# Feature-major queries, gates and branches, interleaved keys and values, and a ring of six

### What is the reference?

```
u = rms_norm(x, norm_mix)                      # 512 x 2048
q, k, v, qi, ki, wi, s_in, g_a, g_b = split(u @ w_in)
y_a = sparse_attention(...)                    # index scores relu(qi.ki) weighed by wi, the top 128 of 512 keys,
                                               # softmax over them with a T5 bias
y_b = s5_branch(s_in, ...)                     # complex diagonal recurrence, gelu, glu
z = sigmoid(g_a) * (y_a @ w_branch_a) + sigmoid(g_b) * (y_b @ w_branch_b)
x = x + z @ w_out
x = x + cross_attention(rms_norm(x), rms_norm(mem), w_cross_q, w_cross_kv, w_cross_o)
x = x + conv_ffn(rms_norm(x), w_up, conv_w, conv_b, w_down)
out = rms_norm(x)
```

### What was edited?

The q, ga, gb, wa and wb products become feature-major (`feature_unit`): 64 columns of the weights are the stationary operand and the 66 rows of the window move, in 32 matmuls for a unit; the outputs are features by rows, in three banks of six, six and four blocks. The window is multiplied by the row norm once. The s product comes first; units of keys stand between those of q, units of values between those of ga. The gates' sigmoids, the queries and the merge are kept by features, so wo has no transposes ahead of it. The ring has six places instead of eight, the state-space area six instead of five, and later weights are no longer loaded among those of m. The quarters of the state-space scan are placed anew: `states` runs eight scans of 128 with starting values, the turning tables move from GpSimd to VectorE, and the last two quarters, with gelu, lie in the memory product. GpSimd takes every second low part of m.

```diff
-RING = 8
+RING = 6
...
-          + [("wa", WIDE)] * HEADS + [("glu", WIDE)] + [("wb", WIDE)] * SB + [("wo", WIDE)] * KD
-          + [("cq", WIDE)] * 4 + [("co", WIDE)] * XH + [("up", WIDE)] * (UP_PASSES * KD + KD // 2) + [("down", WIDE)] * FB)
-AT, COUNT, SIZES, OFFSETS = {}, {}, [], []
+STREAM = [("s", SPLIT)] * (KD // 2)
+for _ in range(KD // 2):
+    STREAM += [("keys", 2 * KEYS), ("q", WIDE), ("q", WIDE)]
+for _ in range(KD // 2):
+    STREAM += [("values", 2 * KVH * P), ("ga", WIDE), ("ga", WIDE)]
+STREAM += ([("gb", WIDE)] * KD + [("m", SPLIT)] * KD
+           + [("wa", WIDE)] * HEADS + [("glu", WIDE)] + [("wb", WIDE)] * SB + [("wo", WIDE)] * KD
+           + [("cq", WIDE)] * 4 + [("co", WIDE)] * XH + [("up", WIDE)] * (UP_PASSES * KD + KD // 2) + [("down", WIDE)] * FB)
+UNITS, SIZES, OFFSETS = {}, [], []
...
+
+S5_SLOTS, LATE_SLOTS, MEM_SLOTS = 6, 3, 2
...
-        return range(RING + 1 if u >= AT["q"] + RING else RING)
+    if u < AT["m"]:
+        return range(RING + 1 if u >= END["values"] + RING else RING)
...
-_next = END["m"] + AHEAD
-LOADS += list(range(AT["m"] + MEM_RING, AT["m"] + MIXED))
-for _u in range(AT["m"] + MIXED, END["m"]):
-    LOADS += [_u, _next]
-    _next += 1
 LOADS += [u for u in range(RING, len(STREAM)) if u not in LOADS]
...
+POOL_LOWS = UNITS["m"][1::2]
+DVE_LOWS = [u for u in SPLITS if u not in POOL_LOWS]
...
+        s_bank = bank[0:4]
+        keys_bank, q_bank = [bank[4], bank[5], bank[3]], [bank[2], bank[1], bank[0]]
+        values_bank, ga_bank = [bank[4], bank[5]], [bank[3], bank[2], bank[1]]
+        gb_bank = [bank[0], bank[4], bank[5]]
+        mk_bank, mv_bank = [bank[3], bank[2]], [bank[1], bank[0]]
+        wa_bank, glu_bank, wb_bank = [bank[4], bank[5], bank[3]], bank[2], [bank[1], bank[0], bank[2]]
...
+            def feature_unit(name, k, rhs, banks, ready=lambda j: None):
+
+                units = len(UNITS[name])
+                w = need(UNITS[name][k])
+                for j, blocks in enumerate(PARTS):
+                    if k == 0:
+                        ready(j)
+                    for b in blocks:
+                        at = (b - blocks.start) * WIN
+                        for h in range(2):
+                            c = b * P + h * HALF_P
+                            ins = mm(banks[j][h * HALF_P:(h + 1) * HALF_P, at:at + WIN], w[:, c:c + HALF_P], rhs(k),
+                                     k == 0 and b == blocks.start, k == units - 1 and b == blocks.stop - 1)
+                    if k == units - 1 and j < len(PARTS) - 1:
+                        ins.then_inc(sem(f"{name}_set"), 1)
+                ins.then_inc(sem("units_done"), 1)
+
+            def window_at(k):
+                return window[:, k, :]
...
+            def keys_unit(u):
+
+                w = need_parts(UNITS["keys"][u])
+                for j, at in enumerate(KEYS_AT):
+                    if u == 0 and j == 2:
+                        pe.wait_ge(sem("s_kept"), 1)
+                    for i in range(2):
+                        k, c = 2 * u + i, i * KEYS + at
+                        ins = three(keys_bank[j][:, :], [a[:, c:c + P] for a in w], [a[:, k, :] for a in (x_hi, x_lo)],
+                                    k == 0, k == KD - 1)
+                ins.then_inc(sem("units_done"), 1)
+
...
+            pe.wait_ge(sem("ones_set"), 1)
             for u in range(KD // 2):
                 w = need_parts(AT["s"] + u)
                 for i in range(2):
                     k = 2 * u + i
+                    pe.wait_ge(sem("x_lo_done"), k + 1)
                     for j in range(QT):
-                        if k == 0 and free[j]:
-                            pe.wait_ge(sem(free[j][0]), free[j][1])
...
-            run("q", AT["q"], KD, 1, T, window_set, left, ready=q_ready,
-                side={0: [s5_turn(0)], 1: [turn_s, s5_past(0)], 2: [s5_drive(0)], 3: [turn_wi], 12: [s5_out(0)],
-                      13: [s5_turn(1)], 15: [s5_past(1)]})
...
-            run("ga", AT["ga"], KD, 1, T, window_set, right,
-                side={2: [s5_drive(1)], 6: idx[0:2], 7: idx[2:4], 8: [s5_out(1), s5_turn(2)], 9: [s5_past(2)] + idx[4:6],
-                      10: idx[6:8], 11: idx[8:10], 12: idx[10:12], 13: [s5_drive(2), add_heads]})
...
-            run("gb", AT["gb"], KD, 1, T, window_set, left,
-                side={1: [s5_out(2), s5_turn(3)], 2: [s5_past(3)], 8: [s5_drive(3)], 9: [spread_mask(0), spread_mask(1)],
-                      10: [spread_mask(2)], 12: [logits(0), logits(1)], 14: [s5_out(3), turn_prob(0), logits(2)],
-                      15: [turn_prob(1)]})
...
+            q_jobs = {0: [turn_s, turn_b], 6: [s5_turn(0)], 7: [s5_past(0)], 8: [s5_drive(0)], 9: [s5_turn(1)], 13: [s5_past(1)]}
+            for k in range(KD):
+                if k % 2 == 0:
+                    keys_unit(k // 2)
+                feature_unit("q", k, window_at, q_bank, q_ready)
+                for job in q_jobs.get(k, ()):
+                    job()
+
...
+            ga_jobs = {0: [turn_wi, s5_out(0), s5_turn(2)], 1: [s5_drive(1)] + idx[0:2], 2: idx[2:5], 3: idx[5:8], 4: idx[8:11],
+                       5: idx[11:12] + [add_heads], 6: [s5_past(2)], 9: [s5_out(1), s5_turn(3)], 10: [s5_drive(2)],
+                       13: [s5_past(3)]}
+            for k in range(KD):
+                if k % 2 == 0:
+                    values_unit(k // 2)
+                feature_unit("ga", k, window_at, ga_bank, ga_ready)
+                for job in ga_jobs.get(k, ()):
+                    job()
+
...
+            gb_jobs = {0: [turn_values], 7: [spread_mask(0), spread_mask(1)], 8: [spread_mask(2)], 10: [logits(0), logits(1)],
+                       13: [turn_prob(0), logits(2)], 14: [turn_prob(1)]}
+            for k in range(KD):
+                feature_unit("gb", k, window_at, gb_bank, gb_ready)
+                for job in gb_jobs.get(k, ()):
+                    job()
 
...
-                    9: [logits(5)], 10: [turn_prob(4)], 11: [weigh(3)], 13: [turn_prob(5)], 15: [weigh(4)],
-                    18: [weigh(5)], 26: [mem_norms]}
-            for s in range(SETS):
-                pe.wait_ge(sem("gate_a_done"), s + 1)
+                    8: [s5_out(2)], 9: [logits(5)], 10: [turn_prob(4), s5_drive(3)], 11: [weigh(3)], 13: [turn_prob(5)],
+                    15: [weigh(4)], 18: [weigh(5)], 22: [s5_out(3)], 26: [mem_norms]}
...
-            run("wa", AT["wa"], HEADS, 1, T, lambda s, k: ya[:, s, k * S:(k + 1) * S], right, ready=wa_ready)
...
+            for k in range(HEADS):
+                feature_unit("wa", k, lambda i: ya[:, i, :], wa_bank, wa_ready)
...
-            run("wb", AT["wb"], SB, 1, T, lambda s, k: y[:, k, START[s]:START[s] + S], left)
+            pe.wait_ge(sem("mem_values"), MT)
+            for k in range(SB):
+                feature_unit("wb", k, lambda i: y[:, i, :], wb_bank)
...
-            run("wo", AT["wo"], KD, 1, T, lambda s, k: act_z[:, s, k, :], right, ready=turned_rows("z", rows, "merged", 0))
+            pe.wait_ge(sem("merged"), len(PARTS))
+            run("wo", AT["wo"], KD, 1, T, lambda s, k: sig_b[:, k, START[s]:START[s] + S], right)
...
+            mult(window[:, :, :], window[:, :, :], norm[:, FIRST:T].unsqueeze(1).to_broadcast([P, KD, WIN])).then_inc(
+                sem("window_ready"), 1)
+            split_low(UNITS["keys"][2])
...
+            def states(q, between=lambda: None):
+
+                for n in range(2):
+                    copied(dve, f"drive{q}{n}")
+                go(mult(s1, sin, im))
+                go(mult(s2, sin, re))
+                gone()
+                go(mult(re, cos, re))
+                go(mult(im, cos, im))
+                gone()
+                go(plus(re, re, s1))
+                go(minus(im, im, s2))
+                gone()
+                between()
+                dve.wait_ge(sem("past_done"), q + 1)
+                for j in range(SB):
+                    mag = s5p[:, 18, SB * j + q:SB * j + q + 1].to_broadcast([P, P])
+                    for n, (z, w) in enumerate(((s1, re), (s2, im))):
+                        go(nc.vector.tensor_tensor_scan(z[:, j, :], mag, w[:, j, :], state[:, q % 2, n, j:j + 1], ALU.mult, ALU.add))
+                gone()
+                w = slice(P - WIN, P)
+                c, s, zr, zi = cos[:, :, w], sin[:, :, w], s1[:, :, w], s2[:, :, w]
+                xr, xi, t1, t2 = xs[:, 0, :, :], xs[:, 1, :, :], re[:, :, 0:WIN], im[:, :, 0:WIN]
+                go(mult(xr, c, zr))
+                go(mult(t1, s, zi))
+                go(mult(xi, s, zr))
+                go(mult(t2, c, zi))
+                gone()
+                go(minus(xr, xr, t1))
+                nc.vector.scalar_tensor_tensor(out=xi, in0=xi, scalar=-1.0, in1=t2, op0=ALU.mult, op1=ALU.subtract).then_inc(
+                    sem("states_ready"), 1)
+                gone()
...
+
+            def keep_keys():
+
+                used(dve, "keys")
+                w = slice(ID, ID + IH)
```

(181 more changed lines are left out.)

542 lines of the change are left out of this document (224 added, 318 removed).

### What did one profiled run look like?

The page is one execution under the profiler, slowest core; times in us unless marked ns, Lnnn a source line. Parts: engine busy times, 40 slices in busy tenths (PEclk is TensorE's granted clock), DMA queues, the critical chain, the costliest instruction groups (busy, mean ns, idle before and its releaser), DMA issues.

```text
span 907.9 us, 15169 instructions; the slowest of 8 cores (901.2 to 907.9 us)
## 1 busy us (share of the span) xinstructions
PE 818.3 (90%) x6688; PEld 356.9 (39%) x6688; DVE 299.6 (33%) x467; ACT 145.0 (16%) x243; POOL 240.7 (27%) x401
## 2 busy tenths in 40 slices
PE   5999999699999999989998799999999999866664
PEld 4787763233333358833225422222222225211111
DVE  5973407528379656321002120123020303200001
ACT  5641123011220154220001110100000000000001
POOL 0788948566757000000000000031130303100000
PEclk9999999788878789999888678899999999999998
DMA  9644779996567647999999767999999999999995
GB/s 268 210 130 155 187 280 289 366 281 249 175 215 262 230 141 233 330 313 331 343 348 335 247 232 282 323 342 345 341 336 338 345 344 329 344 336 344 339 339 187
DMA packets 42841, 257.95 MB, mean 284 GB/s; under 512 B 5048, under 2 KB 5048, under 8 KB 15000
## 3 DMA queue, kind: packets, MB, share of 16 engines
q1 hardware_dynamic: 41040, 252.45, 82.5%
q10 hardware_dynamic: 1736, 4.54, 1.9%
HBM read 255.66 MB, written 1.18 MB: 283 GB/s over the span
## 4 chain that ended last, share of the span: by engine, by line
PE 66%; DMA 18%; DVE 7%; POOL 4%; issue 3%; ACT 1%; ACTq 0%; SPq 0%; DVEq 0%; POOLq 0%
PE bank L347 64%; DMA s_area<-wstream 8%; DMA ring<-wstream 7%; DMA keys_area<-wstream 4%; POOL s_area L1534 2%; PE bank L384 2%; DVE s_area L781 2%; POOL state L1534 1%; DVE s_area L787 1%; DVE s_area L784 1%; DVE acc L1019 0%; DVE ring_parts L816 0%; DVE late L781 0%; ACTq L1287 0%; ACT ring_parts L1265 0%
## 5 line engine op out<-in xcount | busy, mean ns | idle before, releaser
L347 PE MATMUL bank<-ring,window 128*32 128x512 f32 x1104 | 145.5, 676 | 2.6 <-issue 1.7
L1534 POOL TENSOR_TENSOR relu<-late,par 128x1024 f32<-128x1024 f32 (+1 forms) x6 | 16.3, 2715 | 436.9 <-DVE late L791 436.9
L347 PE MATMUL bank<-ring,acc 128*32 128x512 f32 (+1 forms) x1104 | 125.5, 615 | 0.3 <-DVE acc L781 0.3
L1534 POOL TENSOR_TENSOR s_area<-s_area 128x512 f32<-128x512 f32 (+9 forms) x132 | 113.7, 861 | 44.9 <-DVE s_area L984 20.9
L347 PE MATMUL bank<-x_area_parts,ring_parts 128*128 128x256 f32 (+1 forms) x352 | 80.5, 347 | 13.6 <-DVE late_parts L784 11.5
L347 PE MATMUL bank<-s_area,acc 128*32 128x512 f32 (+1 forms) x768 | 84.1, 599 | 0.0
L347 PEld LDWEIGHTS bank<-ring,window 128*32 128x32 f32 x1104 | 38.7, 120 | 95.1 <-issue 94.1
L347 PEld LDWEIGHTS bank<-ring,acc 128*32 128x32 f32 x1104 | 35.8, 114 | 86.3 <-issue 83.9
L347 PE MATMUL bank<-ring_parts,x_area_parts 128*128 128x512 f32 x224 | 65.9, 399 | 1.6 <-DVE s_area L781 1.1
L347 PEld LDWEIGHTS bank<-x_area_parts,ring_parts 128*128 128x128 f32 x352 | 55.9, 195 | 24.9 <-issue 11.2
L787 DVE TENSOR_TENSOR s_rows<-s_rows,bank 128x512 f32<-128x512 f32 x8 | 5.5, 684 | 181.2 <-PE bank L347 181.2
(11 more groups left out here) (246 smaller groups left out, 897.8 us busy)
## 6 DMA issues: line engine op xcount, KB each, us to landing
ring<-wstream SPq DMA_DIRECT2D x118, 1024.0 KB, 16.6
s_area<-wstream SPq DMA_DIRECT2D x46, 1024.0 KB, 21.9
x_area<-wstream SPq DMA_DIRECT2D x26, 1024.0 KB, 16.4
late<-wstream SPq DMA_DIRECT2D x18, 1024.0 KB, 23.0
ring<-wstream SPq DMA_DIRECT2D x24, 512.0 KB, 4.2
keys_area<-wstream SPq DMA_DIRECT2D x9, 1024.0 KB, 23.8
ring<-wstream SPq DMA_DIRECT2D x16, 296.0 KB, 9.3
late<-xt SPq DMA_DIRECT2D x16, 256.0 KB, 11.5
```

The costliest lines, as they stand in the source:

```text
L347: return nc.tensor.matmul(out_, lhs, rhs, start=start, stop=stop)
L1534: return nc.gpsimd.tensor_tensor(out_, a, b, op)
```

### How long did it take before?

| what | value |
|---|---|
| time, median of 3 runs | 915.08 us (912.62 to 915.57) |
| profiled execution, its slowest core's span | 907.9 us |
| profiled execution, its own time | 909.68 us |
| spans of the 8 cores | 901.2 to 907.9 us |
| mean granted clock, 8 cores | 0.889 to 0.922 |
| TensorE busy | 818.3 us (90%) |
| VectorE, ScalarE, GpSimd busy | 299.6, 145.0, 240.7 us |
| read from HBM | 255.66 MB |

### What was predicted before the run?

The prediction took TensorE to set the pace up to about 390 us, and weights after 363 us. It summed 915 - 25 (before the memory product ends) + 11 (late weights) = 901 us, range 868 to 930.

### Faster or slower?

The kernel now needs 5.2% more time.

The changed kernel takes 961.3 us (959.7 to 961.7), the kernel before 913.9 us beside it: ratio 1.0516, 95% interval 1.0489 to 1.0543. It is 47 us slower.

A forecast was written before the change was run, and what follows sets the result against it.

The forecast's parts named there:

- The new unit costs 2.8 us at full clock, so it gains nothing by count.: Feature-major unit: 64 records at 44 ns, 2.8 us, against 2.6 us for a row-major unit at full clock.
- The gain comes by a higher clock.: The array streams less of the time; at clock 0.9 the 48 units cost 3.1 us each, about level, small jobs faster.
- 25 us come off before the memory product ends, and the 7.9 us wait for the first states goes.: Up to the memory product's end: faster small jobs and interleaved exact products, plus the vanished wait, save 25 us.
- Late weights cost 11 us.: Late-opening places and shorter ring: 6 MB less fetched ahead, 18 us at 340 GB/s; idle queues absorb some, leaving 11.
- The other side: a low clock makes the unit 3.5 us, 934 us.: Clock stays near 0.8: 48 units cost 16 us more, 8 us wait saved, 11 us late weights; slower had chance 0.28.

### Why the prediction missed

The forecast was 901 us (868 to 930), faster; measured were 961.3 us, slower. The main cause: in the new order of the small jobs TensorE, which takes its own list in order, stands still for VectorE and ScalarE. Up to the start of the output projection it is busy 48 us less than in the kernel before, and idle 125 us against 29, 96 more. Some 71 of these 96 us are waits for VectorE and ScalarE, some 25 fall into stretches where the queues bring weights without a rest.

With the two late state scans, gelu, the b inputs' turns and the first exponentials moved, and all else left as changed, the kernel took 930.4 us, 31 of the 47 us less. Of these 31, the earlier gelu is 5 to 11 us by opening weight places sooner; the rest is order alone. The last 17 us over the kernel before (913.4 us beside it) stay open. They are spread: 8 ahead of the memory product, 4 in it, 4 in the stage behind it, 2 in the rest. The trace of that kernel still shows waits for the first split of x (18.4 us), for states (13.3) and for an exponential (8.7), but which of them sets the end was not tried, nor a ring of eight places in the new order.

- **The new unit costs 2.8 us at full clock, so it gains nothing by count.** Wrong in size: 2.2 us at the clocks that it got, against 3.2 for a row-major unit, and 2.1 against 2.6 at full clock. The estimate added half a weight load to each stream. Measured are 64 records in 2.09 us, 33 ns each. The stream alone is 28 ns by estimate: 66 columns at 0.85 ns are 56, and two halves run side by side. So the load of one half must run almost wholly under the stream of the other. The Trainium skill states this as a property of tiles ("TensorEngine Tiling (Array Packing)", Key Properties): different tiles can load weights and multiply in parallel; this trace agrees. Put back to 12 row-major matmuls in the new order, with outputs in another layout than the readers take, the kernel took 19 us more.
- **The gain comes by a higher clock.** In part: at 160 to 250 us the granted clock was 0.91 against 0.81, and 0.86 against 0.80 in the next 100 us. But TensorE also idled more there, so this says little of the form.
- **25 us come off before the memory product ends, and the 7.9 us wait for the first states goes.** This is the step that failed. The product ended 47 us later. I had priced what TensorE executes and taken its idle time as given, though the diff moves nearly every job between the units. The wait for the first states did go. But the queries, which VectorE copies behind these states, came 4.9 us late, the states of two later quarters 9.5 and 11.7, a small attention step 11.3, the padded b inputs 15.9 and the first exponential 17.2. The scans of the last two quarters, 13 and 18 us on VectorE with the turning tables that came over from GpSimd, were put into the memory product, whose splits and attention steps VectorE has to do too; the product went from 60 to 89 us. With the scans ahead of it, it took 57.
- **Late weights cost 11 us.** About right. By the start of the output projection the kernel before had loaded 245 GB/s x 434.5 us = 106.5 MB and the changed one 207 x 482.9 = 100.0 MB; the 6 MB taken for it were good. The queues took up all of their 14 us of rest at 500 to 550 us, not half, and from the output projection to the end the changed kernel took 477 us against 473. With gelu early the time fell by 7 to 11 us. How much of this is late places and how much fewer is not shown: a ring of six alone in the kernel before changed nothing measurable (ratio 1.001), and in the new order it was not tried.
- **The other side: a low clock makes the unit 3.5 us, 934 us.** The right side by a wrong way, since the unit got cheaper, not dearer. The range left the waits out, and so it ended at 930.

Why not all the waits count: with the b inputs' turns and the exponentials moved, which took away waits of 15.9 and 17.2 us, the memory product began 30 us sooner and lasted 107 us instead of 89; the time fell by 9 us. And why the cheaper unit did not help everywhere: a unit's 1 MB takes 3.1 us to load at 340 GB/s, so once TensorE has used up what lies ahead, 2.1 us a unit is not reached. The stage from the memory product to the output projection took 45 us, 44 before, with the queues 1.00 busy and TensorE idle for 13.5 us of it.

### What carries over to other kernels?

Where a change moves jobs between engines' queues, price the waits and not only the work: for each job that TensorE meets in its order, ask what stands ahead of its source in VectorE's and ScalarE's order, and what that waits for. Look above all for splits of weights that have not landed yet. Be wary of putting work into a stage that the same engine also feeds: here the scans lengthened the memory product by 30 us. Judge a removed wait by when the next stage ends, since a stage bound by another engine swallows an earlier start.

### What did the runs show of the hardware?

With 64 weight columns in each half of the array and 66 columns moving, plain fp32 ran at 33 ns a record (64 in 2.09 us), while the same 66 columns over 128 weight columns took 119 ns (3.8 us for 32, in the kernel before), both at a granted clock of 1.00. A record of 64 columns is half the work, so in the same time the halves did 1.8 times as much.

A subtraction of 1024 columns on VectorE took 1.22 us at 353 us and 3.41 us at 359.5 us. GpSimd had begun its own subtraction with two inputs in SBUF just before, and held on for 2.4 us:

```profile
359.44 2.40 POOL L1673 TENSOR_TENSOR ring_parts<-ring,ring_parts 128x1024 fp32r<-128x1024 f32 x1 [2.10 <-ACT ring_parts L1405]
```

2.4 + 1.2 is close to 3.4, so VectorE seems to have waited for the whole of it. The Trainium skill says so ("SBUF — State Buffer", Who interferes with whom): a VectorE instruction with two SBUF inputs contends with a GpSimd one that reads SBUF, and of the ports that they share it says that "it's an exclusive lock". This trace agrees. It also shows it inside the scan of quarter 3, where a step of 0.7 us took 2.9 with a GpSimd subtraction begun at 405.90 us (and one at 412.76 took 2.8, with one begun at 412.42):

```profile
405.96 2.90 DVE L867 TENSOR_TENSOR s_area<-s_area 128x512 f32<-128x512 f32 x1
```

Five such meetings in the memory product lengthened VectorE's work by some 9 us, about what the eight low parts given to GpSimd would have cost it (8 x 1.22 us). Giving half of the low parts to GpSimd therefore frees VectorE only where the two don't meet.
